# Scores of a gated attention as two fp32r passes over stacked high and low parts

### Which function is being tuned?

```python
h = rms_norm(x, attn_norm[l])
proj = jnp.einsum('bsd,dc->bsc', h, w_in[l])     # all rows, fp32
# fox: 4 heads, causal over 1024 keys; q and k normed per head
s = jnp.einsum('bqhd,bkhd->bhqk', qi, k) * scale
s = s + (c[..., :, None] - c_t[..., None, :])    # c = cumsum(log_sigmoid(f))
# mlstm: 4 heads, causal, q.k weighted by exp(decays); q and k plain
# swa: 8 query heads on 2 key heads, window of 128 keys; q and k normed per head
g = jax.nn.sigmoid(gates)                        # 4 x 1024 columns
merged = g0 * (y_fox @ w_fox) + g1 * (y_conv @ w_conv) + g2 * (y_mlstm @ w_mlstm) + g3 * (y_swa @ w_swa)
```

### What was edited?

The rows that become score operands are now kept as a high part, rounded to fp32r, and a low part, the rest. For the 13 chunks with such rows GpSimd makes both in `mixer_rows`: a copy that rounds, then a subtraction in place; SyncE stores both. In `gated_attention` a head's own operand holds its high part on 64 contracted rows and its low part on the other 64, and the other operand holds its high part twice: one fp32r pass of 128 rows. A second pass of 68 rows takes the own high part against the other's low part, with four more rows for the parts of the cumulated decay (zeros for the other kinds). The heads' loads grow from 4 or 2 to 8, 6 or 2 transfers; the operands lie over X and other tiles, so that the load of `ml_y` and that of one branch weight come later, and the memsets of the two spare rows go.

```diff
 def mixer_rows(k, HT, vm, biases, sinks, spare, raw):
+    low_rows = {1 + c: k.scratch["fox_qk_low"][c * P:(c + 1) * P, :] for c in range(4)}
+    low_rows.update({5 + c: k.scratch["swa_qk_low"][c * P:(c + 1) * P, :] for c in range(5)})
+    low_rows.update({16 + c: k.scratch["lstm_qk_low"][c * P:(c + 1) * P, :] for c in range(4)})
+    split_no = {j: n for n, j in enumerate(sorted(low_rows))}
...
             def store(j):
-                sp.wait_ge(*left(j))
-                sp.dma_start(chunks[j][2], stage[j % 2][:]).then_inc(stored[j % 2], 16)
+                if j in split_no:
+                    sp.wait_ge(row_splits, 2 * split_no[j] + 1)
+                    sp.dma_start(chunks[j][2], high_rows[:].bitcast(F32)).then_inc(highs_stored, 16)
+                    sp.wait_ge(row_splits, 2 * split_no[j] + 2)
+                    sp.dma_start(low_rows[j], stage[j % 2][:].bitcast(F32)).then_inc(stored[j % 2], 16)
+                else:
+                    sp.wait_ge(*left(j))
+                    sp.dma_start(chunks[j][2], stage[j % 2][:].bitcast(F32)).then_inc(stored[j % 2], 16)
...
         @block.gpsimd
+            for j, n in split_no.items():
+                rows_of_chunk = stage[j % 2]
+                pool.wait_ge(*left(j))
+                if n:
+                    pool.wait_ge(row_splits, 2 * n)
+                    pool.wait_ge(highs_stored, 16 * n)
+                nc.gpsimd.tensor_copy(high_rows[:], rows_of_chunk[:].bitcast(F32)).then_inc(row_splits, 1)
+                pool.wait_ge(row_splits, 2 * n + 1)
+                nc.gpsimd.tensor_tensor(rows_of_chunk[:], rows_of_chunk[:].bitcast(F32), high_rows[:],
+                                        ALU.subtract).then_inc(row_splits, 1)
...
 def gated_attention(k, HT, v2, vm, biases, sinks, fox_y, ml_y, swa_y, first_gates, lower):
...
+                sources = [(own[0:HD, :], highs_of[own_at:own_at + HD, :]), (own[HD:2 * HD, :], lows_of[own_at:own_at + HD, :])]
+                if g < 8 or g % 4 == 0:
+                    sources += [(other[0:HD, :], highs_of[other_at:other_at + HD, :]),
+                                (other[HD:2 * HD, :], highs_of[other_at:other_at + HD, :]),
+                                (other_low[0:HD, :], lows_of[other_at:other_at + HD, :]),
+                                (other_low[HD:HD + 4, :], k.scratch["fox_k"][h * 4:h * 4 + 4, :] if g < 4 else k.scratch["zero_rows"])]
+                if g < 4:
+                    sources += [(own_again[0:HD, :], highs_of[own_at:own_at + HD, :]),
+                                (own_again[HD:HD + 4, :], k.scratch["fox_q"][h * 4:h * 4 + 4, :])]
...
             load_head(0)
-            load_head(1)
-            sp.dma_start(ml_y[:, :, :], k.scratch["mo"].rearrange("(c p) s -> p c s", p=P)).then_inc(mo_in, 16)
             for a in (A11, A22):
                 load_quarter(1, a)
             for q in range(RING):
                 load_quarters(q)
+            load_head(1)
...
                 for at in range(0, width, HALF):
                     to = min(at + HALF, width)
-                    last = nc.tensor.matmul(scores[:, at:to], own[0:HD + 2, t * P:(t + 1) * P], other[0:HD + 2, key + at:key + to],
-                                            start=True, stop=True)
+                    nc.tensor.matmul(scores[:, at:to], own[:, t * P:(t + 1) * P], other[:, key + at:key + to],
+                                     start=True, stop=False)
+                    last = nc.tensor.matmul(scores[:, at:to], own_again[0:HD + 4, t * P:(t + 1) * P],
+                                            other_low[0:HD + 4, key + at:key + to], start=False, stop=True)
                 last.then_inc(products, 1)
```

More of the change, by code:

```diff
@@ L169, in __init__ @@
             self.down_parts = pair(self, "moe_down_ws", [P, 2 * D], overlaid)
+        with ExitStack() as overlaid:
+            self.x_rounded = [self.sb(f"x_rounded{c}", [P, S], F32R, overlaid) for c in range(ST)]
         self.X = sb("X", [P, ST, D])
@@ L2988, in mixer_rows @@
     N_NORMED = 9
+    low_rows = {1 + c: k.scratch["fox_qk_low"][c * P:(c + 1) * P, :] for c in range(4)}
+    low_rows.update({5 + c: k.scratch["swa_qk_low"][c * P:(c + 1) * P, :] for c in range(5)})
+    low_rows.update({16 + c: k.scratch["lstm_qk_low"][c * P:(c + 1) * P, :] for c in range(4)})
+    split_no = {j: n for n, j in enumerate(sorted(low_rows))}
     with k.phase() as ctx:
         weights = [pair(k, f"pr_ws{b}", [P, KD, P], ctx) for b in range(2)]
-        stage = [k.sb(f"pr_stage{b}", [P, S], ctx=ctx) for b in range(2)]
+        stage = [k.sb(f"pr_stage{b}", [P, S], F32R, ctx) for b in range(2)]
+        high_rows = k.sb("pr_high_rows", [P, S], F32R, ctx)
         square = k.sb("pr_square", [P, S], ctx=ctx)
@@ L3001, in mixer_rows @@
         flipped = spare[0].rearrange("p c (h n) -> p (c h) n", n=2 * P)
-        raws, logs, ones, a, top, floor, neg = ([k.X[0:H, c, :] for c in range(3)], [k.X[0:H, c, :] for c in (3, 4)],
+        raws, logs, ones, a, top, floor, minus = ([k.X[0:H, c, :] for c in range(3)], [k.X[0:H, c, :] for c in (3, 4)],
                                                 k.X[0:H, 5, :], k.X[0:H, 6, :], k.X[0:H, 7, :],
@@ L3005, in mixer_rows @@
         totals = [spare[2][0:H, 0, :], spare[2][0:H, 1, :]]
+        total_high, total_low = k.x_rounded[3][0:H, :], k.x_rounded[0][0:H, :]
         acc = [k.ps(f"pr_acc{b}", [P, S], ctx) for b in range(2)]
@@ L3011, in mixer_rows @@
          copied, absed, logged, rows_made, turned, row_stored, rel_in, bucketed, wb_made, hot_made, wb_product, wb_rows,
-         wb_stored, wb_loaded, wb_turns, upright) = k.sems(
+         wb_stored, wb_loaded, wb_turns, upright, row_splits, highs_stored) = k.sems(
             "pr", "cleared highs lows products left_normed left_plain stored0 stored1 squared summed meaned rooted bias_in "
             "copied absed logged rows_made turned row_stored rel_in bucketed wb_made hot_made wb_product wb_rows "
-            "wb_stored wb_loaded wb_turns upright")
+            "wb_stored wb_loaded wb_turns upright row_splits highs_stored")
         w_loaded, stored = k.row_weights_in, (stored0, stored1)
@@ L3044, in store @@
             def store(j):
-                sp.wait_ge(*left(j))
-                sp.dma_start(chunks[j][2], stage[j % 2][:]).then_inc(stored[j % 2], 16)
-            def store_rows():
[L3049 to L3056, removed]
+                if j in split_no:
[6 more added lines that the diff above has]
+                    sp.dma_start(chunks[j][2], stage[j % 2][:].bitcast(F32)).then_inc(stored[j % 2], 16)
+            def store_rows():
+                fox_q = k.scratch["fox_q"].rearrange("(h n) s -> h n s", n=4)
+                fox_k = k.scratch["fox_k"].rearrange("(h n) s -> h n s", n=4)
+                sp.wait_ge(cleared, 3)
+                for n in range(2):
+                    sp.dma_start(fox_q[:, 2 + n, :], minus).then_inc(row_stored, 16)
+                    sp.dma_start(fox_k[:, n, :], ones).then_inc(row_stored, 16)
+                sp.wait_ge(rows_made, 5)
+                for n, total in enumerate((total_high, total_low)):
+                    sp.dma_start(fox_q[:, n, :], total.bitcast(F32)).then_inc(row_stored, 16)
+                    sp.dma_start(fox_k[:, 2 + n, :], total.bitcast(F32)).then_inc(row_stored, 16)
                 sp.dma_start(k.scratch["mlstm_row"], top).then_inc(row_stored, 16)
+                zeros = k.ones64[0:4, HD:2 * HD].rearrange("p (o n) -> p o n", o=1).broadcast_to([4, S // HD, HD])
+                sp.dma_start(k.scratch["zero_rows"].rearrange("p (o n) -> p o n", n=HD), zeros).then_inc(row_stored, 16)
             def store_window():
@@ L3098, in _ @@
             store(N - 1)
-            sp.wait_ge(row_stored, 16 * 5)
+            sp.wait_ge(row_stored, 16 * 10)
+            sp.wait_ge(highs_stored, 16 * len(split_no))
             sp.wait_ge(k.blocks_kept, 64)
@@ L3107, in _ @@
             nc.gpsimd.memset(vm[:, :, :, HD:HD + 1], 1.0).then_inc(cleared, 1)
+            nc.gpsimd.memset(minus, -1.0).then_inc(cleared, 1)
             nc.gpsimd.memset(bucket[:], -1.0).then_inc(wb_made, 1)
@@ L3128, in turn_gate_rows @@
             def turn_gate_rows():
-                pe.wait_ge(rows_made, 5)
+                pe.wait_ge(rows_made, 6)
                 for n, row in enumerate((a, floor)):
@@ L3195, in leave @@
                         act.wait_ge(stored[j % 2], 16 * ((j - 1) // 2 if j % 2 else j // 2 - 1))
-                    nc.scalar.activation(stage[j % 2][:], acc[j % 2][:], ACT.Sigmoid if kind == sigmoid else ACT.Copy
+                    nc.scalar.activation(stage[j % 2][:].bitcast(F32), acc[j % 2][:], ACT.Sigmoid if kind == sigmoid else ACT.Copy
                                          ).then_inc(left_plain, 1)
@@ L3251, in normalise @@
                     dve.wait_ge(stored[j % 2], 16 * ((j - 1) // 2 if j % 2 else j // 2 - 1))
```

(82 more changed lines are left out.)

### What did one profiled run look like?

How to read it: one execution, slowest core, us unless ns; L and a number is a source line. 1 busy time by engine, 2 the same in 40 slices (tenths; PEclk the granted TensorE clock), 3 DMA queues, 4 the chain that set the end, 5 groups by cost and what they waited for, 6 DMA issues and landing times. The chain is left out here.

```text
span 3215.9 us, 40654 instructions
## 1 busy us (share of the span) xinstructions
PE 3010.4 (94%) x14913; PEld 2476.3 (77%) x14913; DVE 1980.3 (62%) x2873; ACT 1566.4 (49%) x2494; POOL 489.4 (15%) x429
## 2 busy tenths in 40 slices
PE   7998999898969999959999999989999899999999
PEld 6766999686858888858677787777877778888887
DVE  4336888523668888863442434565576576666685
ACT  4225787533548888843521444344453333223443
POOL 0001210000133333220000111113300032222000
PEclk9999999899979999979999999999999999999999
DMA  3334221302168888762242433377764233333653
GB/s 113 90 121 118 60 60 31 114 28 96 66 231 297 296 286 299 249 208 81 77 137 89 120 101 104 108 229 211 208 230 157 73 91 98 103 115 123 226 159 112
DMA packets 299781, 459.71 MB, mean 143 GB/s; under 512 B 47799, under 2 KB 195326, under 8 KB 287042
## 3 DMA queue, kind: packets, MB, share of 16 engines
q1 hardware_dynamic: 274946, 411.72, 40.1%
q10 hardware_dynamic: 9088, 28.58, 2.3%
q0 software_dynamic: 15552, 16.82, 1.8%
HBM read 401.47 MB, written 118.98 MB: 162 GB/s over the span
## 5 line engine op out<-in xcount | busy, mean ns | idle before, releaser
L2866 DVE TENSOR_TENSOR moe_wgu_low<-moe_raw,moe_wgu_high 128x2048 fp32r<-128x2048 f32 x92 | 206.7, 2288 | 45.5 <-ACT moe_wgu_high L2802 39.0
L234 PE MATMUL ga_gate<-second_h_high,ga_ws_high 128*128 128x512 f32 x448 | 197.9, 442 | 12.0 <-DVE ga_ws_low L4202 9.8
L2802 ACT ACTIVATE moe_wgu_high<-moe_raw 128x2048 fp32r<-128x2048 f32 x92 | 171.2, 1909 | 20.2 <-ACT moe_y L2811 20.2
L236 PE MATMUL ga_gate<-second_h_high,ga_ws_low 128*128 128x512 f32 x448 | 180.5, 403 | 0.0
L235 PE MATMUL ga_gate<-second_h_low,ga_ws_high 128*128 128x512 f32 x448 | 179.7, 401 | 0.0
L234 PE MATMUL pr_acc<-second_h_high,pr_ws_high 128*128 128x512 f32 x336 | 138.6, 412 | 12.9 <-DVE pr_stage L3252 9.8
L234 PE MATMUL up_bank<-second_h_high,up_w_high 128*128 128x512 f32 x352 | 139.1, 395 | 9.0 <-DVE up_w_low L3533 7.3
L2971 POOL DMA_INDIRECT moe_rows<-scratch_ffn_rows,slot_of_block x47 | 110.7, 2356 | 226.1 <-PE moe_turned L2755 159.0
L235 PE MATMUL up_bank<-second_h_low,up_w_high 128*128 128x512 f32 x352 | 138.6, 394 | 0.0
L236 PE MATMUL up_bank<-second_h_high,up_w_low 128*128 128x512 f32 x352 | 138.4, 393 | 0.0
L236 PE MATMUL pr_acc<-second_h_high,pr_ws_low 128*128 128x512 f32 x336 | 132.3, 394 | 0.0
(11 more groups left out here) (672 smaller groups left out, 8628.1 us busy)
## 6 DMA issues: line engine op xcount, KB each, us to landing
moe_raw<-in_w_expert_gate_dram SPq DMA_DIRECT2D x32, 1024.0 KB, 4.9
moe_raw<-in_w_expert_up_dram SPq DMA_DIRECT2D x32, 1024.0 KB, 7.4
moe_raw_down<-in_w_expert_down_dram SPq DMA_DIRECT2D x32, 1024.0 KB, 5.9
scratch_gates<-ga_stage SPq DMA_DIRECT2D x96, 256.0 KB, 2.5
scratch_expert_rows<-moe_y ACTq DMA_DIRECT2D x46, 512.0 KB, 4.5
ga_w<-in_w_in_dram SPq DMA_DIRECT2D x92, 256.0 KB, 3.7
scratch_hidden<-X SPq DMA_DIRECT2D x77, 256.0 KB, 2.1
down_rows<-scratch_hidden SPq DMA_DIRECT2D x73, 256.0 KB, 3.1
```

What stands on the lines that cost most here:

```text
L234: nc.tensor.matmul(out, w[0], x[0], start=start, stop=False)
L236: return nc.tensor.matmul(out, w[1], x[0], start=False, stop=stop)
L2802: nc.scalar.activation(wgu[i % 2][0][:, :, m, :], raw[(2 * i + m) % RAW][:].rearrange("p (c n) -> p c n", n=FF), ACT.Copy).then_inc(up_hig ...
L2866: nc.vector.tensor_tensor(wgu[i % 2][1][:, :, m, :], raw[(2 * i + m) % RAW][:].rearrange("p (c n) -> p c n", n=FF), wgu[i % 2][0][:, :, m, ...
```

### How fast was the old version?

| | |
|---|---|
| measured, median of 3 | 3213.64 us |
| profiled execution, span | 3215.9 us |
| TensorE / VectorE / ScalarE / GpSimd busy | 94% / 62% / 49% / 15% |
| row projections, 1490 to 1770 us: TensorE busy | 263.7 of 280 us, GpSimd 0 us |
| fox heads, 1770 to 1936 us: TensorE busy | 161.5 of 166 us |
| mlstm heads, 1936 to 2084 us: TensorE busy | 141.1 of 148 us |
| window heads and last gates, 2084 to 2345 us: TensorE busy | 242.7 of 261 us, DMA share 0.69 |
| store of normed rows to HBM, 9 chunks | first normalised rows at 1519.3 us, ninth at 1634.9 us |

### What was expected?

The prediction took TensorE to bound the gated attention and a loop outside TensorE to bound the normed chunks' row projections. Its terms, -35 + 33 = -2 us, gave 3212 us, range 3188 to 3238.

### What happened to the run time?

Run time went up by 0.83%.

The changed kernel took 3239.08 us, the median of five runs, against 3213.64 us before: a ratio of 1.0083 (95% interval 1.005 to 1.0116), slower by 0.8%. Ratios and intervals here go by the fast runs alone, which leaves out one run of the kernel before, 3274.13 us. The slots of the attention became shorter, and the row projections lost more than that.

What follows compares the result with a forecast made beforehand.

Steps and rivals of the forecast that it cites:

- The ring: Row projections, normed chunks: weights load behind the previous chunk's store and are split before its roots; GpSimd joins, eight laps.
- what a score costs is paid in full: Gated attention: TensorE, busy 545 of 575 us, sets the pace, so 86 us of score passes become 47.
- GpSimd adds 4.1 us a lap, 33 us in all: Row projections, normed chunks: copy, subtraction and semaphores lengthen each lap by 4.1 us, 33 us over eight.
- The copy was put at 1.3 us: GpSimd's copy in the normed chunks: about 1.3 us, from a 0.96 us memset and half the subtraction.
- The subtraction was put at 2.6 us: GpSimd's subtraction of 1,024 columns in the normed chunks: about 2.6 us, from 1.38 us for 512 columns.
- The plain chunks have slack enough: Row projections, plain chunks: GpSimd's work there fits in existing slack; no cost was put in the sum.
- 35 of 39 us are kept: Gated attention: fp32r scores save some 39 us over sixteen heads, of which 35 us count as gain.
- Only 3 to 5 us were allowed: Gated attention: narrow passes' weight loads and larger loads before the first head may take back 3 to 5 us.
- The way to slower: Row projections: copy dear as subtraction, bigger store delays weights; 6 us a lap, 48 against 28 kept, 3,234 us; no separate chance.

### Why was the prediction wrong?

The main cause of the loss: GpSimd's two operations, the copy and the subtraction that split a chunk's rows into a high and a low part, stand inside a ring that sets the pace of nine normed chunks. The ring is: normalised rows, their store, the next weights' load behind that store in SyncE's queue, the split of those weights on ScalarE, the roots behind that split, the next normalised rows. With GpSimd's split and its stores put alone into the kernel before, the time rose by 45 us, to 3256.96. With the changed kernel's weight loads put ahead of its stores it fell from 3239.08 to 3174.77 us, and ScalarE's wait for weights went from 82.7 us to nothing. Outside the ring the split, with the same operations, no longer lengthened the laps: they took 109.3 us, against 115.6 before the change.

The forecast was 35 us gained in the attention and 33 lost in the rows, a sum of -2 us, against +22.1 in the traces. The ring was foreseen rightly; the steps that failed are three terms of the sum, all mis-sized to the same side. The gain of the attention was 25.5 us in place of 35, the loss in eight laps 40.4 in place of 33, and the plain chunks, put at nothing, cost 7.2. The largest miss is the attention's: that what a score costs is paid in full did not hold in the window heads.

Point by point:

- *The ring and its eight laps.* Right. ScalarE's wait for weights and the two orders of the same loads and stores show it, and so does where the 40.4 us stand: all between the normalised rows and the issue of the next weights.
- *GpSimd adds 4.1 us a lap, 33 us in all.* Too low. GpSimd's part of the ring grew by 5.4 us a lap, and since the rest got a little shorter the laps grew by 5.05 each, 40.4 in eight. The copy was put at 1.3 us, from a memset and half a subtraction, and measured 2.67. By itself it takes 1.04 us; in six of the eight laps VectorE's 2.28 us sum of token blocks came right behind the normalised rows, and the copy ended only after it. With these sums moved out of the laps the copy took 1.15 us and the laps 143.1 us, 3.4 each more than before in place of 5.05. The memset of 0.96 us could not show this: it too ran beside a VectorE operation with inputs in SBUF, and ended before it, but a memset reads no tile. The subtraction was put at 2.6 us and measured 2.62, in part by luck: seven of the eight took 2.37 to 2.40 us, and one, beside a scan on VectorE, 4.25.
- *The plain chunks have slack enough.* Wrong for the first of them: two loads of their weights still stand behind stores of normed rows or wait on in the same queue, and ScalarE waited 16.5 and 14.1 us for them, where before it waited 10.5 and 10.9. The laps to the next two plain copies were 18.5 and 16.0 us, where before they were 12.8 and 12.9, and the stretch behind the laps cost 7.2 us. With loads ahead of stores it was 127.6 us, less than the 131.7 of before. Not all of the 7.2 us is shown to be the split's: with the split alone the stretch took 136.2 us, and with the new scores alone, without the split, 134.4.
- *What a score costs is paid in full, and 35 of 39 us are kept.* The saving itself was right: TensorE's busy time between the scores fell by 38.1 us. That it is paid in full held for the fox and mlstm heads (26.2 us less busy, 26.7 us less time) and failed in the window heads, whose slots are the shortest (3.8 us before, against 4.7 and 5.0): 11.9 us less busy, 3.5 us less time. There TensorE's waits grew, for the gate weights from 4.1 to 6.6 us, for the softmax chain (the minimum and the turned weights) from 1.9 to 6.1, for the tile ahead of the output product from 1.8 to 3.5. TensorE's idle time between the scores rose from 23.2 to 31.1 us, and the first score came 4.7 us later, since eight transfers had to land in place of four; TensorE waited 4.6 us for them, and before for none. Only 3 to 5 us were allowed for all of this. That leaves 25.5 us in the traces. The medians of the timed runs give less: 14.0 us for the new scores put alone on the old rows, and 17.9 between the changed kernel and the split alone.
- *The way to slower, a copy as dear as the subtraction, 48 us against 28, 3,234 us.* In size this is what came, 47.6 us against 25.5 in the traces, and the copy was as dear as the subtraction, 2.67 against 2.62 us. But it came by luck in part: the 48 us were meant for the eight laps, which lost 40.4, and the plain chunks added the rest; the copy is not slow by itself; and the bigger store did not delay the weights, whose way from the issue of the load to their split took 41.8 us in the eight laps against 43.8 before. The upper end of the range, 3238 us, stood too close above this rival.

What stays open is the spread: with the new scores and the old rows the timed runs had a median 12 us above the profiled execution, and the changed kernel one 6.5 us above, which no trace here explains. So the gain of the attention is known only roughly: the readings run from 14.0 us, by the medians, to 26.9, in the trace of the kernel with the new scores and the old rows. That the waits in the window heads took the rest of their saving is read from the trace; no run took those waits away.

### What carries over to other kernels?

Before work goes to an idle engine, follow the ring in which its result stands: here a store that waits for the new work also holds up every load behind it in the same queue, so 3.4 to 5.1 us were paid in each lap, and the order of one store and one load was worth 64 us in the changed kernel. Price an operation on GpSimd by what VectorE does at the same moment, and not by an instruction that reads no tile. When a matmul gets shorter, read from the same stretch which waits it was hiding: 38 us of matmul time bought 25 in the traces, nearly all of it outside the shortest slots.

### What did the runs show of the hardware?

GpSimd's copy of 128x1024 takes 1.04 us alone and 3.03 us when VectorE's tensor-tensor sum of 2.28 us, with two inputs in SBUF, began just before it: it ends 0.9 us after the sum, as if it had waited for it. The Trainium skill says the same in "SBUF — State Buffer", section "SBUF: two separate sides": VectorE and GpSimd share a pair of ports as an exclusive lock, which a VectorE operation with two SBUF inputs also takes against a GpSimd operation that reads SBUF. This trace agrees, with 1.04 against 3.03 us. A memset of the same size on GpSimd, which reads no tile, took 0.96 us in the kernel before and ended while VectorE's operations with inputs in SBUF, begun before it, still ran:

```profile
1419.57 2.60 DVE L4689 SCALAR_TENSOR_TENSOR X<-ahead_swa_y,route_w,X 128x1024 f32<-128x1024 f32 x2
1419.71 0.96 POOL L4561 MEMSET pr_w<- 128x1024 f32 x1 [5.52 <-DVE mt_ws_low L4681]
```

VectorE can be the one that waits. In the changed kernel its scan of 4x1024 took 3.00 us, against 2.28 before, in the lap in which GpSimd's copy was under way when it began, and the subtraction behind that copy then took 4.25 us:

```profile
1592.29 1.96 POOL L3142 CAST pr_high_rows<-pr_stage 128x1024 fp32r<-128x1024 f32 x1 [13.35 <-DVE pr_stage L3282]
1593.38 3.00 DVE L3298 TENSOR_TENSOR_SCAN swa_y<-X 4x1024 f32<-4x1024 f32 x1
```

TensorE, idle before eight of the chunks for 38.3 us in all, also came back slower. Its timeline of after, from an idle time of 5.31 us on:

```profile
1612.75 0.77 PE L236 MATMUL pr_acc<-second_h_high,pr_ws_high 128*128 128x512 f32 x1 [5.31 <-DVE pr_stage L3282]
1613.31 0.63 PE L237 MATMUL pr_acc<-second_h_low,pr_ws_high 128*128 128x512 f32 x1
1613.74 0.63 PE L238 MATMUL pr_acc<-second_h_high,pr_ws_low 128*128 128x512 f32 x1
```

The products start 0.43 us apart, the pace of 1.2 GHz, where they start 0.23 us apart at 2.4 GHz; the mean granted clock of the laps was 0.86 against 0.97 before, and 0.97 again with the loads ahead of the stores. In the ring the lower clock cost nothing that shows: the parts of the laps outside GpSimd's operations took 2.9 us less than before. What it cost behind the laps was not tried.
